# A 15-tile first stage, a separate order for VectorE, and split weight buffers in a one-layer decoder trunk with a mixture of experts

## What was changed

The first stage also computes the fourth 128-column tile of B's q (`bq`) and the 8 columns of dt, so w_in comes in rows of 384 and 1544 columns, and the group G_BQ of the second stage has three tiles. `sum_cols` for the next 256 features stands inside the second feature tile of the present ones. The step DT leaves TensorE. VectorE follows a list of its own, DVE_STEPS, in which the convolution is in two halves (CV) and the w_mod transfers are counted (`mods`). In the second stage weights have buffers 0 and 1, w_mod has buffers 2 and 3. The column sums of shift2 and scale2 are taken as four wide products of 512 columns each into 32 partitions, copied by ScalarE, and turned by four small products (MT).

```diff
@@ -42,7 +42,9 @@
 B_Q, B_KV = 1536, 2048
 C_Z, C_XS, C_BC, C_DT = 2304, 2816, 3328, 3840
 D_Q, D_K, D_V = 3848, 4360, 4872
-FIRSTW = 3 * GW + 2 * P
+BQ_LATE = 3 * P
+FIRST_B, FIRST_D = 3 * P, 3 * GW + 8
+FIRSTW = FIRST_B + FIRST_D
 
 GROUPS = [D_Q, D_K, D_V, C_XS, C_BC, B_Q, B_KV, C_Z, A_B, A_C, A_X]
...
@@ -51,14 +53,28 @@
 
 
 STEPS = [
-    ("g", 3, 0), ("D1", 0), ("g", 3, 1), ("D2", 0), ("g", 4, 0), ("D3", 0), ("D1", 1), ("g", 4, 1),
-    ("D2", 1), ("g", 5, 0), ("D3", 1), ("N", 3), ("DT", 0), ("g", 5, 1), ("C0", 0), ("g", 7, 0), ("C1", 0),
+    ("g", 3, 0), ("D1", 0), ("g", 3, 1), ("D2", 0), ("DT", 0), ("g", 4, 0), ("D3", 0), ("D1", 1), ("g", 4, 1),
+    ("D2", 1), ("g", 5, 0), ("D3", 1), ("CS", 0), ("g", 5, 1), ("N", 3), ("C0", 0), ("g", 7, 0), ("C1", 0),
     ("g", 7, 1), ("C2", 0), ("C1", 1), ("g", 8, 0), ("C2", 1), ("g", 8, 1), ("N", 2),
     ("g", 9, 0), ("B1", 0), ("g", 9, 1), ("B2", 0), ("g", 10, 0), ("B3", 0), ("B1", 1), ("g", 10, 1), ("B2", 1),
     ("wo", 0, 0), ("B3", 1), ("N", 0), ("wo", 1, 0), ("N", 1), ("M", 0), ("wo", 0, 1), ("M", 1),
-    ("wo", 1, 1), ("wo", 2, 0), ("M", 2), ("R", 0), ("wo", 2, 1), ("R", 1), ("wo", 3, 0), ("R", 2),
+    ("wo", 1, 1), ("MT", 1), ("wo", 2, 0), ("M", 2), ("R", 0), ("MT", 2), ("wo", 2, 1), ("R", 1), ("wo", 3, 0), ("R", 2),
     ("wo", 3, 1), ("R", 3), ("M", 3),
 ]
+
+
+DVE_STEPS = [
+    ("mods", 5), ("D1", 0), ("mods", 1), ("D2", 0), ("DT", 0), ("CV", 0), ("mods", 2), ("D1", 1), ("mods", 1),
+    ("D2", 1), ("CV", 1), ("NS", 3), ("mods", 2), ("C0", 0), ("N", 3), ("mods", 2), ("C1", 0), ("mods", 2),
+    ("C2", 0), ("C1", 1), ("mods", 1), ("C2", 1), ("mods", 3), ("N", 2), ("mods", 2), ("B1", 0), ("mods", 2),
+    ("B1", 1), ("A", 0), ("mods", 2), ("N", 0), ("NS", 1), ("mods", 1), ("N", 1), ("mods", 2), ("X", 0),
+    ("mods", 3), ("X", 1), ("M", 1), ("mods", 1), ("M", 2), ("X", 2), ("X", 3),
+]
+
+
+MODS_BEHIND = {("g", 3, 0): 2, ("g", 3, 1): 3, ("g", 4, 0): 1, ("g", 4, 1): 2, ("g", 5, 0): 1, ("g", 5, 1): 2,
+               ("g", 7, 0): 2, ("g", 7, 1): 2, ("g", 8, 0): 1, ("g", 8, 1): 3, ("g", 9, 0): 2, ("g", 9, 1): 2,
+               ("wo", 0, 0): 2, ("wo", 1, 0): 2, ("wo", 0, 1): 2, ("wo", 1, 1): 3}
 
 
 NORM_NO = {s[1]: i + 1 for i, s in enumerate(s for s in STEPS if s[0] == "N")}
@@ -91,14 +107,11 @@
     for g in range(KT // 2):
         items += [("cols", g, 0), ("cols", g, 1), ("first", g)]
     left = [("mod", r, k) for r in (1, 2) for k in range(KT)]
-    n = 0
     for s in STEPS:
         if s[0] in ("g", "wo"):
             items.append(s)
-            for _ in range(1 if n % 3 == 2 else 2):
-                if left:
-                    items.append(left.pop(0))
-            n += 1
+            for _ in range(MODS_BEHIND.get(s, 0)):
+                items.append(left.pop(0))
     assert not left
     return items
...
@@ -201,8 +215,12 @@
         junk_f = hid
         gate1_b = at(ACC_B, D)
         gate2_h = at(H1 + 3072, 1024)
...
+        eslot = [i * SLOT for i in EORDER] + [ACC_B, ACC_A]
         fin_b, z = at(eslot[0], D), at(eslot[1], NT, D)
...
@@ -258,7 +275,17 @@
         pe_no = {it: n for n, it in enumerate(pes)}
 
         NFIRST = KT + KT // 2
-        slot_of = [n % NSLOT if n < NFIRST else (n - NFIRST) % NSLOT_B for n in range(NITEMS)]
+        weights = [it for it in ITEMS[NFIRST:] if it[0] != "mod"]
+        weight_no = {it: n for n, it in enumerate(weights)}
+
+        def home(n):
+
+            it = ITEMS[n]
+            if n < NFIRST:
+                return n % NSLOT
+            return 2 + mod_no[it] % 2 if it[0] == "mod" else weight_no[it] % 2
+
+        slot_of = [home(n) for n in range(NITEMS)]
...
@@ -290,6 +317,10 @@
         def pair(g):
 
             return 2 if g in (G_XS, G_BQ, G_AB, G_AX) else 0
+
+        def tiles(g):
+
+            return 3 if g == G_BQ else 4
...
@@ -361,13 +392,15 @@
                 elif it[0] == "first":
                     rows = w_in[0, it[1] * 2 * P:(it[1] + 1) * 2 * P, :].rearrange("(k p) n -> p k n", p=P)
                     dst = dst[:, 0:2 * FIRSTW].rearrange("p (k n) -> p k n", k=2)
-                    sp.dma_start(dst[:, :, 0:3 * GW], rows[:, :, D_Q:D_Q + 3 * GW]).then_inc(slot_full[slot], 16)
-                    sp.dma_start(dst[:, :, 3 * GW:], rows[:, :, B_KV:B_KV + 2 * P]).then_inc(slot_full[slot], 16)
+                    sp.dma_start(dst[:, :, FIRST_B:], rows[:, :, C_DT:C_DT + FIRST_D]).then_inc(slot_full[slot], 16)
+                    sp.dma_start(dst[:, :, 0:FIRST_B], rows[:, :, B_Q + BQ_LATE:B_Q + BQ_LATE + FIRST_B])\
+                      .then_inc(slot_full[slot], 16)
                     continue
                 elif it[0] == "g":
                     _, g, half = it
-                    dst = dst.rearrange("p (k n) -> p k n", n=512)
-                    src = w_in[0, half * 1024:(half + 1) * 1024, GROUPS[g]:GROUPS[g] + 512]\
+                    n_cols = P * tiles(g)
+                    dst = dst[:, 0:8 * n_cols].rearrange("p (k n) -> p k n", n=n_cols)
+                    src = w_in[0, half * 1024:(half + 1) * 1024, GROUPS[g]:GROUPS[g] + n_cols]\
                         .rearrange("(k p) n -> p k n", p=P)
                 else:
...
                                      ACT.Copy).then_inc(ev("h1_raw"), 1)
-            act.dma_start(wdt, w_in[0, :, C_DT:C_DT + 8].rearrange("(k p) n -> p k n", p=P)).then_inc(ev("small_in"), 16)
...
+
+            for kv in range(2):
...
-            act.dma_start(acc[1][0:1, :], b_mod[:, 4096:8192]).then_inc(ev("bias_in1"), 16)
-            act.wait_ge(ev("acc_zeroed2"), 1)
-            act.dma_start(acc[2][0:1, :], b_mod[:, 8192:12288]).then_inc(ev("bias_in2"), 16)
-
-            dest = {G_DQ: (dq, 0.125), G_DK: (dk, 1.0), G_DV: (dv, 1.0), G_XS: (xraw[:, 0:4, 3:], 1.0),
-                    G_BC: (xraw[:, 4:8, 3:], 1.0), G_BQ: (bq, 0.125), G_Z: (zg, 1.0), G_AB: (ab, 1.0),
-                    G_AC: (ac, 1.0)}
-
-            act.wait_ge(proj_used, KT // 2)
-            for n in (G_DK, G_DQ, G_DV):
...
@@ -570,16 +607,14 @@
                     nc.scalar.activation(rstd_b, bank(4)[:, 0:SEQ], ACT.Sqrt, scale=1.0 / GW, bias=eps)\
                       .then_inc(ev("N_root"), 1)
                 elif k == "DT":
-                    act.wait_ge(ev("dtT_done"), 1)
-                    nc.scalar.activation(dtT[0:8, :], bank(7)[0:8, 0:SEQ], ACT.Copy).then_inc(ev("dtT_out"), 1)
-
                     act.wait_ge(ev("dt_raw"), 1)
-                    act.wait_ge(ev("small_in"), 112)
+                    act.wait_ge(ev("small_in"), 96)
...
+                    act.wait_ge(ev("conv_done"), 2)
                     nc.scalar.activation(xc, xc, ACT.Silu).then_inc(ev("xc_ready"), 1)
                 elif k == "C1":
                     act.wait_ge(ev("C_seg"), n + 1)
...
                     nc.scalar.activation(gate1_b, bank(4, 4), ACT.Copy).then_inc(ev("M_out0"), 1)
+                elif k == "M" and n in (1, 2):
+
+                    act.wait_ge(ev(f"M_summed{n}"), 1)
+                    nc.scalar.activation(m_rows, bank(7), ACT.Copy).then_inc(ev("M_rows"), 1)
...
                         c0 = m * 2 * P + kk * P
-                        ins = mm(bank(6)[:, 2 * kk + m:2 * kk + m + 1], accg[:, g % 2, c0:c0 + P], ones[:, 0:1],
-                                 start=True, stop=True)
+                        c1 = SUMS + 4 * g + 2 * kk + m
+                        ins = mm(bank(6)[:, c1:c1 + 1], accg[:, g % 2, c0:c0 + P], ones[:, 0:1],
+                                 start=(g == kk == m == 0), stop=True, skip_group_check=True)
                 ins.then_inc(ev("cols_summed"), 1)
 
             def first_groups(k):
 
                 pe.wait_ge(ev("h1_ready"), k + 1)
                 w = arrived(pe, ("first", k // 2))[:, 0:2 * FIRSTW].rearrange("p (k n) -> p k n", k=2)[:, k % 2, :]
+                wq = w[:, FIRST_B + 8:]
+                mm(bank(7)[:, 0:SEQ], w[:, P:2 * P], h1T[:, k, :], start=(k == 0), stop=False,
+                   skip_group_check=True)
+                mm(bank(6)[:, 0:SEQ], w[:, 0:P], h1T[:, k, :], start=False, stop=False, skip_group_check=True)
+                for t in range(NT):
+                    mm(bank(7 - t)[:, SEQ:SEQ + P + 8], h1T[:, k, t * P:(t + 1) * P],
+                       w[:, 2 * P:3 * P + 8], start=False, stop=(k == KT - 1), skip_group_check=True)
+                for t in range(NT):
+                    mm(bank(4 + t), h1T[:, k, t * P:(t + 1) * P], wq[:, 2 * GW:3 * GW],
+                       start=(k == 0), stop=(k == KT - 1))
                 for m in range(8):
 
-                    mm(ps[:, m * SEQ:(m + 1) * SEQ], w[:, m * P:(m + 1) * P], h1T[:, k, :],
-                       start=(k == 0 and m % 2 == 0), stop=(k == KT - 1 and m % 2 == 1), skip_group_check=True)
-                for t in range(NT):
-                    ins = mm(bank(4 + t), h1T[:, k, t * P:(t + 1) * P], w[:, 2 * GW:3 * GW],
-                             start=(k == 0), stop=(k == KT - 1))
-
```

(150 more changed lines are left out.)

10 lines of the change are left out of this document (1 added, 9 removed).

## The program it belongs to

```python
mod = silu(c) @ w_mod + b_mod                      # 2048 -> 6 * 2048
h = rmsnorm(x, norm1_g) * (1 + scale1) + shift1
proj = h @ w_in                                    # 2048 -> 5384 columns, four head groups
# A gated conv3 (1536 columns), B sliding-window attention (768: q 512, k 128, v 128),
# C Mamba-2 SSD (1544: z 512, x 512, B and C 512, dt 8), D stick-breaking attention (1536)
mix = concat(rmsnorm(A), rmsnorm(B), C, rmsnorm(D)) @ w_out
x = x + gate1 * mix
h = rmsnorm(x, norm2_g) * (1 + scale2) + shift2
# router: 1 of 4 expert groups, top 2 of its 4 experts; expert: 2048 -> 1024 -> 2048, SiLU-gated
x = x + gate2 * moe(h)
out = rmsnorm(x, final_g)
```

## Where the time went without the edit

| | before |
|---|---|
| median of 3 runs | 1547.73 us |
| the profiled execution's own time | 1544.43 us |
| its span | 1542.6 us |
| TensorE matmul busy | 1454.7 us (94%) |
| VectorE busy | 564.7 us (37%) |
| ScalarE busy | 174.3 us (11%) |
| DMA, mean over the span | 372 GB/s, 573.72 MB |
| first product of a second-stage group | starts at 164.40 us |
| first gather of expert 0 | starts at 562.89 us |

### One profiled run, no edit

How to read it: one execution, slowest core, us unless ns; L and a number is a source line. 1 busy time by engine, 2 the same in 40 slices (tenths; PEclk the granted TensorE clock), 3 DMA queues, 4 the chain that set the end, 5 groups by cost and what they waited for, 6 DMA issues and landing times.

```text
span 1542.6 us, 16343 instructions
## 1 busy us (share of the span) xinstructions
PE 1454.7 (94%) x7178; PEld 765.7 (50%) x7178; DVE 564.7 (37%) x754; ACT 174.3 (11%) x312; POOL 14.2 (1%) x22
## 2 busy tenths in 40 slices
PE   4898999999999999999999899899999999999994
PEld 4666887888645555344434334244343443443431
DVE  4776366968775043221221111221211122211113
ACT  3000332211100112011001001011010110100102
POOL 2000000000000000000000000000000000000000
PEclk9999999999999999999999999999999999999998
DMA  9999687779698589999999999999999999999992
GB/s 331 359 362 380 239 307 319 299 301 381 258 395 333 212 327 413 421 420 420 421 419 420 420 420 420 420 420 420 420 414 405 406 420 420 421 420 387 402 418 87
DMA packets 122807, 573.72 MB, mean 372 GB/s; under 512 B 8750, under 2 KB 43706, under 8 KB 68794
## 3 DMA queue, kind: packets, MB, share of 16 engines
q1 hardware_dynamic: 118168, 566.33, 91.7%
q10 hardware_dynamic: 4516, 5.50, 1.1%
HBM read 569.71 MB, written 2.10 MB: 371 GB/s over the span
## 4 chain that ended last, share of the span: by engine, by line
PE 68%; DMA 15%; SPq 8%; DVE 6%; ACT 1%; issue 1%; ACTq 0%; DVEq 0%
PE ps L1076 21%; PE ps L1107 13%; DMA mem<-in_moe_w_up 11%; PE ps L1023 8%; PE ps L778 7%; PE ps L999 6%; SPq L358 6%; DVE mem L1233 3%; PE ps L1044 3%; DMA mem<-in_moe_w_gate 2%; PE ps L1085 2%; DVE mem L1215 1%; SPq L364 1%; DMA mem<-in_w_in 1%; PE ps L1111 1%; DMA mem<-in_w_mod 1%
## 5 line engine op out<-in xcount | busy, mean ns | idle before, releaser
L1076 PE MATMUL ps<-mem 128*64 128x512 f32 x2048 | 456.7, 595 | 21.9 <-DMA mem<-in_moe_w_up 17.9
L1076 PEld LDWEIGHTS ps<-mem 128*64 128x64 f32 x2048 | 141.0, 137 | 319.0 <-issue 318.6
L1215 DVE TENSOR_TENSOR mem<-mem,ps 128x1024 f32<-128x1024 f32 (+1 forms) x100 | 100.9, 1038 | 355.2 <-PE ps L1044 186.3
L1107 PE MATMUL ps<-mem 128*64 128x512 f32 x1024 | 226.3, 595 | 0.8 <-ACT mem L672 0.8
L778 PE MATMUL ps<-mem 128*128 128x256 f32 x896 | 196.5, 380 | 1.8 <-ACT mem L523 1.1
L1215 DVE TENSOR_TENSOR mem<-ps,mem 128x512 f32<-128x512 f32 (+6 forms) x89 | 57.3, 675 | 367.0 <-PE ps L1107 208.6
L778 PEld LDWEIGHTS ps<-mem 128*128 128x128 f32 x896 | 169.4, 190 | 26.1 <-ACT mem L523 1.3
L1233 DVE SCALAR_TENSOR_TENSOR mem<-mem 128x4096 f32<-128x4096 f32 x32 | 143.4, 4482 | 23.9 <-DMA mem<-in_w_mod 23.1
L1107 PEld LDWEIGHTS ps<-mem 128*64 128x64 f32 x1024 | 70.9, 137 | 143.2 <-issue 141.8
L1023 PEld LDWEIGHTS ps<-mem 128*128 128x128 f32 x1024 | 123.1, 196 | 15.8 <-issue 13.8
L1023 PE MATMUL ps<-mem 128*128 128x96 f32 x1024 | 128.5, 284 | 0.1
(11 more groups left out here) (255 smaller groups left out, 638.9 us busy)
## 6 DMA issues: line engine op xcount, KB each, us to landing
mem<-in_moe_w_gate SPq DMA_DIRECT2D x64, 2048.0 KB, 22.9
mem<-in_moe_w_up SPq DMA_DIRECT2D x64, 2048.0 KB, 25.2
mem<-in_moe_w_down SPq DMA_DIRECT2D x64, 2048.0 KB, 25.2
mem<-in_w_mod SPq DMA_DIRECT2D x32, 2048.0 KB, 9.2
mem<-in_w_mod SPq DMA_DIRECT2D x32, 1024.0 KB, 12.7
mem<-in_w_in SPq DMA_DIRECT2D x14, 2048.0 KB, 13.5
mem<-in_w_out SPq DMA_DIRECT2D x8, 2048.0 KB, 13.3
mem<-in_w_in SPq DMA_DIRECT2D x8, 1536.0 KB, 12.0
```

The lines of the kernel that those rows point to most:

```text
L1076: ins = mm(bank(own(e) + m)[XH * hf:XH * hf + XH, :], xg[e % 2][:, kt, 0:XH], ws[m][:, kk, hf * 512:(hf + 1) * 512], start=(kt == 0), stop ...
L1107: ins = mm(bank(own(e) + 1 + q)[XH * h:XH * h + XH, :], hidT[:, f, 0:XH], w[:, f % 2, c0:c0 + 512], start=(f == 0), stop=(f == 7))
L1215: return V.tensor_tensor(o, a, b, op)
```

## Expected

It took transfers to bound the first stage, TensorE the second, and full DMA with TensorE almost as full the expert stage. About 22 us saved, less 3.0 us of transfers and 3 to 4 us of waits: net about 16, 1532 us (1523 to 1543).

## Measured

The kernel needs nearly the same time, 0.46% less.

The changed kernel takes 1539.68 us (median of 5 runs, 1539.07 to 1543.66), beside 1547.73 us of the kernel before on the same chip. The ratio is 0.9954, with a 95% interval of 0.9938 to 0.9970: faster, by 8 us in the medians and 7 us by the ratio, where 16 were forecast. The profiled execution took 1539.68 us with a span of 1537.7 us, 4.9 us less than the span of before (1542.6 us); the profiled execution of the kernel before was one of its shorter ones, 1544.43 us.

The account below looks back on a forecast made before the run.

Parts of the forecast that it names:

- That an earlier expert stage ends the kernel earlier by as much: Expert stage to end: an expert stage that starts x us earlier ends x us earlier.
- Less TensorE work, about 22 us: Second stage: G_BQ's fourth tile 7.0 us, dt product 7.0, its turn about 1, waits 2.3 and 3.0, sums about 3.
- where 3 were forecast: Second stage, sums of shift2 and scale2: wide products into 32 partitions save about 3 us for both.
- That the wait of 3.0 us for w_out may end with separate buffers: Second stage: TensorE's 3.0 us wait for w_out may end with separate buffers; counted within the about 22 us.
- The first stage 3.0 us longer: First stage, bound by transfers: 1.1 MB more takes 3.0 us at 363 GB/s; the added products hide under the transfers.
- 3 to 4 us for new waits while VectorE keeps pace, at the steps of group C: Second stage: VectorE, with about 143 us of w_mod work, must match faster TensorE; 3 to 4 us allowed for waits.
- its way to a slower end: Second stage: w_mod bursts hold the queue, 22 weight halves each about 1.4 us late, about 1560 us; chance of slower 0.08.

## Review

### Why the prediction was wrong

**The cause of the measured 7 to 8 us.** The change took about 20 us of work and waits off TensorE's path in the second stage, and the stage became only 3.9 us shorter (394.6 against 398.5 us). The rest went into new waits of TensorE: for weights that the in-order SyncE queue held back behind w_mod transfers, each of which waited for one of only two buffers, and for group C's squares, which stood on VectorE behind such a late transfer. The largest is the half of w_out for column block 2: its buffer was free at about 448 us, it was issued at 462.53 us, and TensorE idled 8.88 us and then ran its product in 16.77 instead of 13.8 us. The kernel before had issued it at the same time, 462.51 us, but TensorE came to it only at 479.5 us. With that half of w_out alone issued ahead of two w_mod transfers, nothing else changed, the kernel took 1530.1 us (ratio to the kernel before 0.9899 against 0.9954). With group C's squares and one half of w_in moved as well, it took 1525.2 us (ratio 0.9863), and the first gather started 19.7 us earlier than before instead of 4.5 us. The measured 1539.7 us lie inside the predicted range of 1523 to 1543 us, but the gain is half of the 16 us that were forecast, and one term of the sum is why.

**That an earlier expert stage ends the kernel earlier by as much: right.** From the first gather to the end of the span, the kernel before and the changed one took 979.7 and 979.3 us, and the kernels in which transfers or VectorE's steps were moved 979.1 to 979.3 us. Only the kernel before with separate buffers alone took longer, 981.7 us; this was not followed up.

**Less TensorE work, about 22 us: right in size.** The items add up to 23.3 us with the whole of the 3.0 us for w_out, which did not come, and to 20.3 us without. The three-tile group's halves took 10.4 and 10.6 us against 14.0 each, and the dt product of 7.02 us, the turn over ScalarE and the 2.3 us for group D's squares are gone: TensorE was 17.6 us ahead of the kernel before when it started the w_in group A_B, at 293.2 us. The column sums of shift2 and of scale2 each fell from 3.66 us to 1.07 us plus 0.99 us for the turn, about 3.2 us for both where 3 were forecast. The Trainium skill, page "TensorEngine Tiling (Array Packing)", section Available Configurations, lists four tiles side by side for 128 rows by 32 columns; the trace agrees: four products of 512 columns took 1.07 us into 32 partitions each, and 3.67 us into 128.

**That the wait of 3.0 us for w_out may end with separate buffers: wrong.** It became two waits, of 2.2 and 8.9 us. Separate buffers alone (two for weights, two for w_mod), put into the kernel before, made it slower by 10 us, with a wait of 7.2 us for w_out.

**The first stage 3.0 us longer: not seen.** The second stage started at 163.77 us against 164.40 us; the DMA engines moved 366 and 363 GB/s from 100 to 140 us. Its start varied between 163.8 and 165.5 us over the six kernels with the new first stage and was 162.6 and 164.4 us in the two with the old one, so 3.0 us more are not there, and an effect of 1 us could not be read. Why the added 1.1 MB did not show was not tested; 2,048 rows of 32 bytes for dt are no longer loaded by themselves, and the page shows 6,686 packets under 512 bytes after 8,750.

**3 to 4 us for new waits while VectorE keeps pace, at the steps of group C: the step that failed.** The waits were 7.0 us for group C's squares and 11.1 us for w_out, 18.1 us in all, and the clock behind them cost about 2 us in the sums (3.78 us against 1.73 to 1.92) and 3 us in the w_out product. The kernel before had waited 3.0 us for w_out and had two slow w_out halves of its own (15.5 and 15.6 us), so the new waits are 15.1 us and the clock cost about 1.6 us more than before: of the 20 us taken away they leave 3 to 4, and the stage became 3.9 us shorter. I checked whether VectorE had the busy time to keep pace, and it has (it was busy for 250 of the 397 us from 163 to 560 us); I did not follow when each buffer comes free and what stands behind that issue in the queue. The prediction named just this, the bursts of three holding the in-order queue, as its way to a slower end, but priced it as 1.4 us at each of 22 halves. It came as one wait of 8.9 us at a single half and one of 7.0 us for VectorE's squares, large enough to take half of the forecast gain and too small to take all.

**The separate buffers and the new order: each without the other is slower.** The changed kernel put back on one ring of four buffers took 1560.1 us (ratio to the kernel before 1.0094), the kernel before with separate buffers alone 1556.7 us (1.0066), and the changed kernel, which has both, 1539.7 us (0.9954). With one ring, VectorE, with five w_mod steps ahead of its first D step, waits 20 us for buffers that hold weights in use. With separate buffers but the old order, the queue stands 264 us waiting for VectorE's steps, against 45 us in the kernel before. No experiment here took the new order and the separate buffers apart from the smaller TensorE work, so what the pair is worth without it stays open.

### What to carry to other kernels

When several streams share one in-order DMA queue, a transfer whose buffer is still in use holds back everything issued behind it, also transfers whose own buffer is free. So place each transfer by the moment its buffer comes free, not only by when its data is needed, and put the stream that the critical engine reads ahead of bursts of the other. When work is taken off the critical engine, check at each later transfer that issue time plus the measured time to landing (here 12 to 14 us for a half of 2 MB) is still ahead of the engine's new arrival.

### What was not expected of the hardware

A wait can cost more than itself: behind TensorE's idle 8.88 us a 13.8 us product took 16.77 us at a mean granted clock of 0.83, and behind 7.01 us idle the sums took 3.78 instead of 1.73 to 1.92 us. Issuing that w_out half ahead of two w_mod transfers won 12.4 us of stage time for a wait of 8.9 us. It is not so of every wait, nor only of waits: behind a wait of 2.24 us the half at 451.54 us took 13.97 us, and in the kernel before a half at 497.87 us, behind small products and no wait for data, took 15.60 us.

The queue's waits show on SyncE only: from 163 to 560 us the queue waited 197.8 us for VectorE's steps in the changed kernel, and the DMA engines moved 217 GB/s from 460 to 500 us, against 420 in the expert stage. The Trainium skill, page "DMA: Bandwidth & Descriptors", section on the anatomy of one DMA, says that the DMA engines never wait for a semaphore themselves and that such a wait is held by the sequencer that issues; the trace agrees, as the late w_out half shows its delay ahead of its issue at 462.53 us.
